# Two operations of a state space stage are put on GpSimd, with a second output buffer

**Trace summary.** One profiled execution on the slowest core, in us unless ns is written; L12 is line 12 of the kernel. 1 busy time (PEld: TensorE's weight loads), 2 busy tenths in 40 slices (PEclk: granted clock), 3 DMA queues, 4 the chain that ended last, 5 costly groups with the idle time before them and its releaser, 6 DMA issues. The chain is left out here.

```text
span 2775.3 us, 30471 instructions
## 1 busy us (share of the span) xinstructions
PE 2312.4 (83%) x11009; PEld 1627.8 (59%) x11009; DVE 1175.2 (42%) x2165; ACT 753.6 (27%) x1216; POOL 119.5 (4%) x169
## 2 busy tenths in 40 slices
PE   5999967596877777847999868887999896899897
PEld 4688733484322222316788646666788684788685
DVE  4320055546111111126433475446567524666623
ACT  3221232510100000018222125522444311444311
POOL 0000000001211111100001000000000000000000
PEclk9999978795999999978999989988999998999998
DMA  4011300437999999945214300035223323223322
GB/s 146 29 46 55 111 1 8 163 118 269 365 417 413 416 413 403 411 156 178 80 45 152 122 20 20 1 130 173 84 91 96 105 95 129 69 91 98 105 92 83
DMA packets 157527, 416.26 MB, mean 150 GB/s; under 512 B 21506, under 2 KB 66793, under 8 KB 141057
## 3 DMA queue, kind: packets, MB, share of 16 engines
q1 hardware_dynamic: 139968, 371.04, 35.9%
q0 software_dynamic: 17472, 44.10, 4.7%
HBM read 389.61 MB, written 45.38 MB: 157 GB/s over the span
## 5 line engine op out<-in xcount | busy, mean ns | idle before, releaser
L2608 PE MATMUL ps_up<-big_rounded,weight_ring_rounded 128*128 128x512 f32 x2112 | 495.5, 397 | 17.8 <-DVE weight_ring_rounded L2492 17.8
L2608 PEld LDWEIGHTS ps_up<-big_rounded,weight_ring_rounded 128*128 128x128 f32 x2112 | 399.4, 189 | 113.5 <-DVE weight_ring_rounded L2492 9.4
L1406 PE MATMUL ps_hid<-big,gatheredT 128*64 128x512 f32 x1024 | 261.2, 668 | 80.4 <-DMA big<-in_moe_w_dram 78.8
L2731 PE MATMUL ps_down<-weight_ring_rounded,hidden_rounded 128*128 128x512 f32 x1056 | 248.7, 398 | 24.1 <-DVE weight_ring_rounded L2492 24.1
L2492 DVE TENSOR_TENSOR weight_ring_rounded<-weight_ring,weight_ring_rounded 128x1024 fp32r<-128x1024 f32 x132 | 160.3, 1222 | 235.2 <-ACT weight_ring_rounded L2486 233.8
L2731 PEld LDWEIGHTS ps_down<-weight_ring_rounded,hidden_rounded 128*128 128x128 f32 x1056 | 200.9, 191 | 71.9 <-DVE weight_ring_rounded L2492 25.0
L1406 PEld LDWEIGHTS ps_hid<-big,gatheredT 128*64 128x64 f32 x1024 | 90.1, 154 | 250.4 <-issue 248.6
L2486 ACT ACTIVATE weight_ring_rounded<-weight_ring 128x1024 fp32r<-128x1024 f32 x132 | 138.4, 1057 | 233.3 <-DMA weight_ring<-in_w_down_dram 172.1
L360 PE MATMUL ps_mix_in<-big_rounded,weight_ring_rounded 128*128 128x512 f32 x768 | 180.3, 397 | 0.0
L360 PE MATMUL ps_gla_in<-weight_ring_rounded,big_rounded 128*128 128x512 f32 x768 | 178.6, 395 | 0.0
L315 DVE TENSOR_TENSOR weight_ring_rounded<-weight_ring,weight_ring_rounded 128x2048 fp32r<-128x2048 f32 x30 | 68.3, 2289 | 242.7 <-ACT weight_ring_rounded L310 242.6
(11 more groups left out here) (416 smaller groups left out, 2784.7 us busy)
## 6 DMA issues: line engine op xcount, KB each, us to landing
big<-in_moe_w_dram SPq DMA_DIRECT2D x192, 1024.0 KB, 20.5
weight_ring<-in_w_up_dram SPq DMA_DIRECT2D x176, 256.0 KB, 3.0
weight_ring<-in_w_down_dram SPq DMA_DIRECT2D x88, 256.0 KB, 2.8
ada_piece<-in_w_ada_dram POOLq DMA_DIRECT2D x32, 512.0 KB, 4.1
weight_ring<-in_gla_w_in_dram SPq DMA_DIRECT2D x12, 1024.0 KB, 4.9
weight_ring<-in_w_in_dram SPq DMA_DIRECT2D x12, 1024.0 KB, 5.8
big<-in_x_dram SPq DMA_DIRECT2D x16, 512.0 KB, 9.5
contribution_now<-contributions SPq DMA_DIRECT2D x16, 512.0 KB, 5.0
```

Source lines behind the costliest of these rows:

```text
L1406: last = pe.matmul(B.psU[rows_of_half(h), s, :].rearrange("p (w n) -> p w n", w=2), B.xT[s][:, k, rows_of_half(h)], m.w13[u][:, :, k, :], ...
L2608: last = pe.matmul(ps[:, 4 * s + n, :], R(weights[i][:, k, c * P:(c + 1) * P]), R(m.hT[j](2 * q + k)), start=(q == k == i == j == 0), stop ...
L2731: last = pe.matmul(ps[:, t, c, :], u[i][:, k, t * P:(t + 1) * P], R(weights[j][:, c, :]), start=(k == i == j == 0), stop=(k == FT - 1 and ...
```

**Old kernel.**

| quantity | value |
|---|---|
| median of three runs | 2778.06 us |
| the profiled execution's own time | 2777.17 us |
| its span in the trace | 2775.3 us |
| mean granted clock of TensorE | 0.919 |
| busy over the whole span: PE, DVE, ACT, POOL | 83%, 42%, 27%, 4% |
| the stage in the trace (VectorE, first to last operation) | 1562.5 to 1640.0 us |
| 1579 to 1588 us, 9.00 us: DVE, PE, ACT, POOL busy | 8.43, 6.20, 0.98, 0.00 us |
| 1588 to 1640 us, 52.00 us: DVE, PE, ACT, POOL busy | 48.28, 34.30, 3.92, 0.00 us |

**Computes.**

```python
a_cs = jnp.cumsum(A, axis=2)
seg = a_cs[:, :, :, None] - a_cs[:, :, None]
decay_ls = jnp.exp(jnp.where(causal, seg, -jnp.inf))
cb = jnp.einsum('bclgn,bcsgn->bclsg', Cm, Bm)
y_diag = jnp.einsum('bclsg,bclsge,bcsgep->bclgep', cb, decay_ls, X)
...
def step(h, inp):
    st, dec = inp
    return h * dec[..., None, None] + st, h
...
y_off = jnp.einsum('bclgn,bcgepn,bclge->bclgep', Cm, prev, jnp.exp(a_cs))
# in ssd_mixer:
y = y_diag + y_off
y = y + d_skip.astype(jnp.float32)[:, None] * xs
y = y.reshape(b, s, SSD_WIDTH) * jax.nn.silu(z.astype(jnp.float32))
```

**Patch.**

`weighted_steps` moves from VectorE's program to a new program for GpSimd, and with it the product of the output with z. The single output buffer y becomes two, used in turn. Two semaphores are added: y_made tells GpSimd that an output is complete, and z_done tells VectorE that a buffer has been read, which it waits for from the third pair on. VectorE's drains before and behind the product with z are gone.

```diff
--- before.py
+++ after.py
@@ -2011,7 +2011,8 @@
         X = [sb(f"x_dt{u}", [P, SH, SHD]) for u in range(2)]
         XD = [sb(f"x_skip{u}", [P, SH, SHD]) for u in range(2)]
         XE, Bt, CB = sb("x_to_end", [P, SH, SHD]), sb("b_tokens", [P, SG, SN]), sb("cb", [P, SG, CH])
-        S, S_mid, tmp, y = sb("ssd_state", [P, SH, SHD]), sb("ssd_mid", [P, SH, SHD]), sb("ssd_tmp", [P, SH, SHD]), sb("ssd_y", [P, SH, SHD])
+        S, S_mid, tmp = sb("ssd_state", [P, SH, SHD]), sb("ssd_mid", [P, SH, SHD]), sb("ssd_tmp", [P, SH, SHD])
+        ys = [sb(f"ssd_y{u}", [P, SH, SHD]) for u in range(2)]
         psT = ctx.enter_context(nc.psum_tensor("ps_tokens", [P, 2, HALF], F32))
         psS = ctx.enter_context(nc.psum_tensor("ps_small", [P, 4, P], F32))
         psG = ctx.enter_context(nc.psum_tensor("ps_seg", [P, SH, CH], F32))
@@ -2022,6 +2023,7 @@
          upd_ready, mid_ready, state_ready, off0_ready, off_ready, diag_ready, off_read, y_read) = (sem("s_" + n) for n in (
              "masks", "small", "decays", "steps", "seg", "seg_exp", "tokens", "tokens_read", "b_tokens", "x", "M", "update",
              "mid", "state", "off0", "off", "diag", "off_read", "y_read"))
+        y_made, z_done = sem("y_made"), sem("y_times_z")
         z_arrived, v_arrived = [sem(f"z_arrived{u}") for u in range(2)], sem("v_arrived")
         block = ctx.enter_context(nc.Block())
         heads = lambda v: v[:, :, None].to_broadcast([P, SH, SHD])
@@ -2041,6 +2043,26 @@
             for u in range(2):
                 sp.wait_ge(z_arrived[u], 16)
             sp.wait_ge(v_arrived, 16)
+
+        @block.gpsimd
+        def _(pool):
+            def weighted_steps(p):
+                if p >= 2:
+                    pool.wait_ge(seg_ready, p - 1)
+                pool.tensor_tensor(steps[p % 2], own_upto[:, None, :].to_broadcast([P, SH, CH]),
+                                   m.adt[:, p, :, None].to_broadcast([P, SH, CH]), ALU.mult).then_inc(W_ready, 1)
+
+            pool.wait_ge(masks_made, 1)
+            weighted_steps(0)
+            weighted_steps(1)
+            for p in range(TT):
+                if p + 2 < TT:
+                    weighted_steps(p + 2)
+                if p % 4 == 0:
+                    pool.wait_ge(z_arrived[p // 4], 16)
+                pool.wait_ge(y_made, p + 1)
+                z = m.z[:, p, :]
+                pool.tensor_tensor(z, z, ys[p % 2][:, :, :].rearrange("p h n -> p (h n)"), ALU.mult).then_inc(z_done, 1)
 
         @block.scalar
         def _(act):
@@ -2141,12 +2163,6 @@
 
         @block.vector
         def _(dve):
-            def weighted_steps(p):
-                if p >= 2:
-                    dve.wait_ge(seg_ready, p - 1)
-                dve.tensor_tensor(steps[p % 2], own_upto[:, None, :].to_broadcast([P, SH, CH]),
-                                  m.adt[:, p, :, None].to_broadcast([P, SH, CH]), ALU.mult).then_inc(W_ready, 1)
-
             def by_tokens(p):
                 dve.wait_ge(T_ready, p + 1)
                 xs = by_head(psT[:, 0, :])
@@ -2170,8 +2186,6 @@
                 last = dve.tensor_copy(own_after[rows(c), :], m.after[rows(c), rows(c)])
             dve.drain()
             dve.sem_inc(masks_made, 1)
-            weighted_steps(0)
-            weighted_steps(1)
             dve.memset(S[:, :, :], 0.0).then_inc(state_ready, 1)
             by_tokens(0)
             dve.wait_ge(es_made, 1)
@@ -2183,8 +2197,6 @@
                 dve.drain()
                 dve.wait_ge(upd_ready, p + 1)
                 dve.tensor_tensor(S_mid[:, :, :], by_head(psU[:, 0, :]), tmp[:, :, :], ALU.add).then_inc(mid_ready, 1)
-                if p + 2 < TT:
-                    weighted_steps(p + 2)
                 if p + 1 < TT:
                     by_tokens(p + 1)
                 dve.drain()
@@ -2196,18 +2208,15 @@
                     to_end(p + 1)
                     within(p + 1)
                 dve.wait_ge(off_ready, p + 1)
+                if p >= 2:
+                    dve.wait_ge(z_done, p - 1)
+                y = ys[p % 2]
                 dve.tensor_tensor(y[:, :, :], psZ[:, :, :], es_of(0, p), ALU.mult).then_inc(off_read, 1)
                 dve.drain()
                 dve.wait_ge(diag_ready, p + 1)
                 dve.tensor_tensor(y[:, :, :], psY[:, :, :], y[:, :, :], ALU.add).then_inc(y_read, 1)
                 dve.drain()
-                dve.tensor_tensor(y[:, :, :], y[:, :, :], XD[p % 2][:, :, :], ALU.add)
-                dve.drain()
-                if p % 4 == 0:
-                    dve.wait_ge(z_arrived[p // 4], 16)
-                z = m.z[:, p, :]
-                dve.tensor_tensor(z, z, y[:, :, :].rearrange("p h n -> p (h n)"), ALU.mult)
-                dve.drain()
+                dve.tensor_tensor(y[:, :, :], y[:, :, :], XD[p % 2][:, :, :], ALU.add).then_inc(y_made, 1)
 
 
 def band_attention(nc, m, a):
```

**Effect.** Run time stayed within half a per cent, down by 0.29%.

The kernel takes 2768.53 us after the change (median of 6 runs, 2767.56 to 2772.47), against 2777.99 us before (median of 6, 2769.38 to 2782.76). The ratio is 0.9971 with a 95% interval of 0.9960 to 0.9983, a gain of 4.7 to 11.1 us.

What follows compares the result with a forecast made beforehand. The prediction took VectorE to bound the stage at 9.27 us a pair. It summed 10.2 us saved, less 0.6 at the end and 1.5 of holding up, to 8.1 us, so 2770.0 us, range 2767.5 to 2774.5 us.

Steps and rivals of the forecast that it cites:

- VectorE bounds the stage and a pair loses 0.60 and 0.94 us: VectorE's pair of 9.27 us: 0.60 us less without L2147, 0.94 us without the product with z and drains; about 10.2 us.
- GpSimd's operations take about 1.2 us: Duration on GpSimd of an operation reading two operands: estimated at over twice a same-size memset's 0.53 us, some 1.2 us.
- 0.2 us of holding up of VectorE by GpSimd in each pair, 1.5 us in all: Where both engines read two operands from SBUF, L2182 or L2191 is held up 0.2 us a pair, 1.5 us in all.
- The two masked steps ahead of the loop count as nothing: Ahead of the loop: removing two masked steps from VectorE gains nothing, because VectorE waits for TensorE there anyway.
- 0.6 us at the end, for the last product with z: End of the stage: the last product with z lies open behind VectorE, losing about 0.6 us.
- TensorE's slack of 1.70 us, of which 1.54 us are used up, just suffices: Between TensorE's last small product (1597.49) and L2153 (1599.19): 1.70 us of slack, 1.54 used up, so TensorE doesn't become the limit.
- Nothing behind the stage gives the time back: Behind the stage: no gain is lost again, as the next stage begins with its own loads when this one ends.
- The rival of the prediction: GpSimd's two operations take 2 us each and shut VectorE out throughout; kernel about 2800 us; chance of slower 0.05.

**Why the prediction was right, and where its steps missed.**

The cause of the gain: VectorE sets the pace of this stage, two of its operations leave each pair, and both run on GpSimd at a time when they hold up nothing. A pair takes 7.75 us instead of 9.28 us, and the stage 69.82 us instead of 77.52 us. The prediction had 2770.0 us, and 2768.53 us was measured. Step by step:

- **VectorE bounds the stage and a pair loses 0.60 and 0.94 us.** Right. The pairs went from 9.28 to 7.75 us, 1.53 us, against 1.54. Over the seven pairs from the first product of the state and the decays to the last one (the loop) 10.2 us were forecast and 10.65 us measured (65.43 to 54.78 us); one pair of before that took 9.63 us alone gives 0.36 us of what is above the forecast. Each term stands by itself too. With the product kept on VectorE but moved so that its drains go, the period was 8.95 us, so the drains are 0.33 us of the 0.93. With the masked steps alone moved to GpSimd it was 8.67 us wherever GpSimd was idle: 0.60 us. With the product with z alone on GpSimd, the last pair of the loop, which has no masked steps to collide with, fell from 8.67 to 7.75 us: 0.92 us.
- **GpSimd's operations take about 1.2 us.** Right in the mean: the product with z takes 1.26 us when nothing disturbs it (the last one), the masked steps 1.04 us.
- **0.2 us of holding up of VectorE by GpSimd in each pair, 1.5 us in all.** This step missed. In the seven pairs of the loop no VectorE operation was held at all. GpSimd was held instead: its product takes up to 1.66 us where VectorE's product of the state and the decays had already started, 0.40 us more than alone, and that costs nothing. VectorE was held 0.70 us once ahead of the loop, by the masked steps of the third pair, and 0.13 us in the last pair.
- **The two masked steps ahead of the loop count as nothing, as VectorE waits for TensorE there.** Right for VectorE's own time: its wait for TensorE grew from 0.74 to 2.05 us as they left. But the stretch ahead of the loop (the head) grew by 0.81 us, 0.70 of it the hold just named, which the sum had no term for.
- **0.6 us at the end, for the last product with z.** Right for the product, but the stretch behind the loop (the tail) was mis-sized. It grew from 5.94 to 8.08 us, 2.14 us. The open product with z cost 0.57 us, as said. The rest is mostly a new wait of 1.35 us of VectorE for ps_off in the last pair: TensorE was still at the products of that pair. Its granted clock was 0.71 over the tail (0.79 before), and its update of the state took 2.08 us, as at the lower level of 1.2 GHz, where it took 1.16 us before. With one more product on GpSimd in every pair, and with the product with z alone there, the tail took 6.64 and 6.63 us, without this wait. So about 0.7 us of the 2.14 us come back in other kernels with the product on GpSimd, and the wait is not shown to be the change's doing.
- **TensorE's slack of 1.70 us, of which 1.54 us are used up, just suffices.** Too small for the usual pair. With the change the small products end at 1598.04 and VectorE's product of the tokens' inputs and dt, which waits for them, starts at 1599.79: a slack of 1.75 us is left. The pair read for the prediction was one in which TensorE ran slowly (0.65 us for the eight small products, 0.45 us here); one pair earlier they ended at 1586.64, 3.28 us ahead of the VectorE operation. In the first pair the slack did not suffice: VectorE waited 0.44 us for these products, and did not wait for them there before. The other wait, for ps_off, came in the last pair.
- **Nothing behind the stage gives the time back.** Right within 0.67 us in these two traces. What lies behind the stage varied by 6.2 us over six traces, so no more can be said.

The sum by measured terms is 10.65 - 0.81 - 2.14 = 7.70 us, beside the forecast of 8.1. That it came so near is in part luck: the 1.5 us of holding that did not come in the pairs, and the 0.45 us that the loop gave beyond the forecast, nearly make up for the 0.81 us of the head and the 1.54 us of the tail that the sum did not have. The other 1.9 us by which the two spans differ come from outside the stage, where 5 us of scatter were seen.

The rival of the prediction, GpSimd shutting VectorE out, is a real mechanism with a small effect here. It is shown by three kernels. With only the masked steps on GpSimd they start earlier, run into VectorE's product of x_dt and the decays, and hold it 0.27 us: the period is 8.96 us. With only the product with z on GpSimd it runs into the masked steps on VectorE and holds them 0.32 us: 8.66 us. With the whole change and one more product on GpSimd, which nothing waits for, VectorE's product of ssd_mid and the decays takes 1.43 instead of 0.69 us: 8.48 us. So while both engines work, the parts alone save 0.31 and 0.61 us in a pair, together 0.92 us, and the whole change saves 1.53 us. It is more than the sum of its parts since each part alone collides with something that the other takes away or delays. The margin is thin: the masked steps end 0.12 us before the next VectorE operation that they would hold.

The Trainium skill, page "SBUF — State Buffer", section "Who interferes with whom", has this rule: a VectorE instruction with two SBUF inputs contends with a GpSimd instruction that reads SBUF, one with at most one SBUF input does not, and the order of issue decides which of the two waits. The traces agree: the held 128x512 operations of VectorE ended 0.54 to 0.56 us after GpSimd's, whether they had started 0.15 or 1.38 us after it; those with one operand in PSUM kept their 0.68 to 0.69 us beside GpSimd; and where VectorE had started first, GpSimd's product took longer and VectorE's did not.

**What to carry to other kernels.**

Work moved from VectorE to GpSimd brings VectorE's full time only if it falls where VectorE reads at least one operand from PSUM, or where VectorE's operation has started first; list VectorE's operations by where their operands lie, and place GpSimd's operations, with their true durations, in the gaps. Don't value such moves one by one: one of them may delay the other into a gap, or take away what it would collide with. A semaphore that makes GpSimd start later can be worth more than an early start: the masked steps held VectorE when they started as soon as they could, and held nothing in the loop when they came behind the product with z.

**What the runs showed of the hardware.**

- **The hold is not proportional.** Timeline of the changed kernel ahead of the loop, GpSimd's masked steps and VectorE's product of x_dt and the decays:

```profile
1564.70 1.04 POOL L2052 TENSOR_TENSOR big<-own_upto,adt 128x512 f32<-128x512 f32 x1 [2.02 <-PE ps_seg L2099]
1564.91 1.39 DVE L2175 TENSOR_TENSOR x_to_end<-x_dt,decays 128x512 f32<-128x512 f32 x1
```

  L2175 starts 0.21 us after GpSimd and takes 1.39 us instead of 0.69 us. It ends 0.56 us after GpSimd, which ended at 1565.74, and so do operations that started much later beside a GpSimd operation. That is what a wait for the whole of GpSimd's operation looks like; if the two only slowed each other, the later ones would end sooner. The trace shows the held time as busy time of the held engine, so waits of this kind are found by durations and not by idle time.

- **GpSimd's price differs between two products of one size.** The masked steps read two small operands over and over (a mask of 64 columns and 8 steps) and take 1.04 us; the product with z reads two of 512 columns each and takes 1.26 us, both for an output of 128x512. That the small operands are the reason is likely but not shown. The Trainium skill, page "GPSIMD Engine Reference", section "Elementwise — side-by-side cycle accounting", gives two-input operations 2.6 cycles an element at 1.2 GHz; by that an estimate is 1.11 us for 512 elements. The product lies 0.15 us above it. The masked steps lie 0.07 us below it, and there the measurement decides.

- **TensorE's clock at the start of the stage isn't the same in each run.** Timelines of two kernels whose head does the same work on TensorE, first of the kernel before, then of the one with the product with z alone on GpSimd: the second segment product, the first update, and VectorE's operation that waits for it.

```profile
1567.97 1.08 PE L2077 MATMUL ps_seg<-big,own_after 64*64 64x512 f32 x4 [0.79 <-ACT big L2051]
...
1568.97 1.14 PE L2102 MATMUL ps_ends<-x_to_end,b_tokens 64*128 64x256 f32 x8
...
1570.16 0.69 DVE L2185 TENSOR_TENSOR ssd_mid<-ps_ends,ssd_tmp 128x512 f32<-128x512 f32 x1 [0.82 <-PE ps_ends L2102]
```

```profile
1566.19 1.97 PE L2088 MATMUL ps_seg<-big,own_after 64*64 64x512 f32 x4 [0.79 <-ACT big L2062]
...
1568.09 2.08 PE L2113 MATMUL ps_ends<-x_to_end,b_tokens 64*128 64x256 f32 x8
...
1570.21 0.69 DVE L2196 TENSOR_TENSOR ssd_mid<-ps_ends,ssd_tmp 128x512 f32<-128x512 f32 x1 [2.78 <-PE ps_ends L2113]
```

  The same products take 1.08 and 1.14 us in one and 1.97 and 2.08 us in the other. TensorE had stood idle for 3.51 and 3.47 us just ahead of the stage. From 1564 to 1566 us both show a granted clock of 0.50, the lower level of 1.2 GHz. From 1568 to 1570 us, where the stage is 5.5 and 8.1 us old, the kernel before has 1.00, the higher level of 2.4 GHz, and the other still 0.50; over 1560 to 1572 us the means are 0.86 and 0.57. VectorE then waits 2.78 us instead of 0.82 us. What sets the clock there stays open. The difference moves the stage by about 2 us from run to run, as much as one of the two parts of the change brought alone, and is why the experiments were read by their later pairs.
